# Gated delta rule layer: the first tile's turned keys and queries are copied before the first group's exponentials

**Profile.** How to read it: one execution, slowest core, us unless ns; L and a number is a source line. 1 busy time by engine, 2 the same in 40 slices (tenths; PEclk the granted TensorE clock), 3 DMA queues, 4 the chain that set the end, 5 groups by cost and what they waited for, 6 DMA issues and landing times.

```text
span 3855.2 us, 57422 instructions
## 1 busy us (share of the span) xinstructions
PE 3759.4 (98%) x22748; PEld 3285.7 (85%) x22748; DVE 2355.5 (61%) x3565; ACT 1366.8 (35%) x1980; POOL 253.4 (7%) x322
## 2 busy tenths in 40 slices
PE   7998999999999999999998999999999999999999
PEld 7987889998799985999987799888889588888687
DVE  5745577781477765786845578666634566661266
ACT  3322233331333334333322233544411344441143
POOL 0001300000000001000002200000000100000000
PEclk9999999999999999999998999999999999999999
DMA  8642076664376753766732177454621345463443
GB/s 278 234 154 90 5 246 232 228 222 148 133 240 212 243 176 119 248 228 219 236 104 82 52 238 244 164 204 150 205 77 50 115 164 196 164 207 115 163 164 109
DMA packets 453561, 660.96 MB, mean 171 GB/s; under 512 B 15288, under 2 KB 385299, under 8 KB 452904
## 3 DMA queue, kind: packets, MB, share of 16 engines
q1 hardware_dynamic: 432280, 579.48, 44.3%
q0 software_dynamic: 21072, 78.56, 6.4%
HBM read 656.94 MB, written 2.00 MB: 171 GB/s over the span
## 4 chain that ended last, share of the span: by engine, by line
PE 69%; DVE 3%; ACT 1%; issue 1%; POOL 0%; DMA 0%; POOLq 0%; DVEq 0%; ACTq 0%
PE ps L707 11%; PE ps L712 5%; PE ps L709 5%; PE ps L714 5%; PE ps L713 5%; PE ps L735 5%; PE ps L736 5%; PE ps L737 5%; PE ps L1029 4%; PE ps L2885 3%; PE ps L1201 2%; PE ps L2605 1%; PE ps L2608 1%; PE ps L2882 1%; PE ps L1237 1%; PE ps L1405 1%
## 5 line engine op out<-in xcount | busy, mean ns | idle before, releaser
L712 PE MATMUL ps<-parts 128*128 128x256 f32 x2816 | 802.4, 285 | 3.0 <-DVE parts L917 2.1
L713 PE MATMUL ps<-parts 128*128 128x256 f32 x2816 | 796.8, 283 | 0.0
L714 PE MATMUL ps<-parts 128*128 128x256 f32 x2816 | 796.7, 283 | 0.0
L627 DVE TENSOR_TENSOR parts<-ring,parts 128x2048 fp32r<-128x2048 f32 x286 | 654.9, 2292 | 155.3 <-ACT parts L616 145.7
L707 PE MATMUL ps<-parts 128*128 128x512 f32 x1760 | 626.2, 398 | 1.6 <-DVE parts L917 1.6
L616 ACT ACTIVATE parts<-ring 128x2048 fp32r<-128x2048 f32 x286 | 545.2, 1909 | 38.1 <-DMA ring<-in_ffn_w_out 38.0
L712 PEld LDWEIGHTS ps<-parts 128*128 128x128 f32 x2816 | 539.9, 192 | 7.7 <-issue 3.4
L713 PEld LDWEIGHTS ps<-parts 128*128 128x128 f32 x2816 | 540.0, 192 | 3.3
L714 PEld LDWEIGHTS ps<-parts 128*128 128x128 f32 x2816 | 540.0, 192 | 0.0
L709 PE MATMUL ps<-parts 128*128 128x256 f32 x1760 | 493.8, 281 | 0.0
L735 PE MATMUL ps<-parts 128*128 128x512 f32 x1144 | 448.5, 392 | 0.0
(11 more groups left out here) (438 smaller groups left out, 4605.3 us busy)
## 6 DMA issues: line engine op xcount, KB each, us to landing
ring<-in_ffn_w_gu SPq DMA_DIRECT2D x176, 1024.0 KB
ring<-in_ffn_w_in SPq DMA_DIRECT2D x110, 1024.0 KB
ring<-in_ffn_w_down SPq DMA_DIRECT2D x88, 1024.0 KB
ring<-in_ffn_w_out SPq DMA_DIRECT2D x55, 1024.0 KB
ring<-in_gdn_w_in SPq DMA_DIRECT2D x32, 1024.0 KB
arena<-in_w_mod POOLq DMA_DIRECT2D x24, 1024.0 KB, 5.6
xn<-in_w_mod POOLq DMA_DIRECT2D x24, 1024.0 KB, 5.7
arena<-in_w_mod POOLq DMA_DIRECT2D x48, 512.0 KB, 9.0
```

The costliest lines, as they stand in the source:

```text
L627: nc.vector.tensor_tensor(blocks(gu_lo[:, f % GU_SLOTS, :]), gu_raw(g, j), blocks(gu_hi[:, f % GU_SLOTS, :]), ALU.subtract).then_inc(gu_lo ...
L712: nc.tensor.matmul(dst, w_u[:, m, :], h_hi[:, k, :], start=(k == 0), stop=False)
L713: nc.tensor.matmul(dst, w_u[:, m, :], h_lo[:, k, :], start=False, stop=False)
L714: ins = nc.tensor.matmul(dst, w_l[:, m, :], h_hi[:, k, :], start=False, stop=(k == KD - 1))
```

**Starting point.**

| what | before |
|---|---|
| time, median of 3 runs | 3859.81 us (3850.92 to 3861.04) |
| the profiled execution's own time | 3856.85 us |
| its span in the profile | 3855.2 us |
| mean granted TensorE clock | 0.991 of full |
| TensorE matmul busy | 3759.4 us, 98% |
| VectorE busy | 2355.5 us, 61% |
| ScalarE busy | 1366.8 us, 35% |
| mean DMA rate | 171 GB/s |

**Reference program.**

```python
def gated_deltanet(h, w_in, conv_w, a_log, dt_bias, norm_g, w_out):
    proj = h @ w_in
    qkv = jax.nn.silu(causal_depthwise_conv(proj[..., :3 * GDN_DIM], conv_w))
    z = proj[..., 3 * GDN_DIM:4 * GDN_DIM]
    ...
    q = l2norm(q) * GDN_HEAD_DIM ** -0.5
    k = l2norm(k)
    beta = jax.nn.sigmoid(b_logit)
    g = -jnp.exp(a_log) * jax.nn.softplus(a + dt_bias)
    o = chunk_gated_delta_rule(q, k, v, g, beta)
    o = rmsnorm(o, norm_g) * jax.nn.silu(heads(z))
    return o.reshape(bsz, seq, GDN_DIM) @ w_out

def chunk_gated_delta_rule(q, k, v, g, beta):
    g_cum = jnp.cumsum(g, axis=-1)
    seg = g_cum[..., :, None] - g_cum[..., None, :]
    decay = jnp.where(incl, jnp.exp(jnp.where(incl, seg, 0.0)), 0.0)
    kk = jnp.einsum('bhnid,bhnjd->bhnij', k, k)
    ...
    qk = jnp.einsum('bhnid,bhnjd->bhnij', q, k) * decay
```

**Patch.** In ScalarE's program of the delta rule, the four copies of the first tile (`to_rows(0)`) now stand before the two exponentials of group 0 (`decay(0)`). Nothing else is changed; the instructions and their waits are the same.

```diff
@@ gdn_act @@
         act.wait_ge(gdn_gates, 6 * j + 5)
         nc.scalar.activation(g_kd, g_t2[:, 0:8], ACT.Exp)
         nc.scalar.activation(g_eg, g_gc, ACT.Exp).then_inc(gdn_gates, 1)
+        to_rows(0)
         decay(0)
-        to_rows(0)
         z_half(0)
         to_rows(1)
         table("natural_log_exp_and_others")
```

**Estimate beforehand.** TensorE was taken as the engine everything else waits for; 5.5 us saved at its waits minus 1 us for the clock gives 4.5 us off 3859.8 us. Predicted 3855 us, between 3849 and 3861 us 8 times in 10.

**After the run.** Run time stayed within half a per cent, down by 0.23%.

| what | before | after |
|---|---|---|
| time, median of 20 runs each | 3857.94 us (3848.91 to 3866.72) | 3847.78 us (3844.84 to 3855.19) |
| ratio to before, 95% interval | | 0.9977 (0.9971 to 0.9983) |
| the profiled execution's own time | 3856.85 us | 3845.16 us |
| its span | 3855.2 us | 3843.5 us |
| mean granted TensorE clock | 0.991 | 0.992 |

The kernel became faster by 0.23%: 10.2 us between the medians, 8.9 us by the ratio (6.6 to 11.2 us). The forecast of 3855 us had the direction; the gain is twice the 4.5 us that its sum gave. The median of 3847.8 us lies 1.2 us under the low end of 3849 us; the ratio applied to the 3859.8 us that were known then gives 3850.9 us, inside it.

A forecast was written before the change was run, and what follows sets the result against it.

The forecast's parts named there:

- the 4.5 us that its sum gave: Whole kernel: 5.5 us saved at the waits minus 1 us given back through the clock, out of 3859.8 us.
- the wait for the copies sets TensorE's pace: First tile's turns, before z(2): TensorE idles 3.03 us for ScalarE's copies; copies first leave about 0.3 us of it.
- 5.5 us less: Four waits of TensorE for ScalarE's copies, 6.6 us in total over two layers: saving of about 5.5 us.
- the later exponentials cost nothing: Group 0 on ScalarE: exponentials come about 0.6 us later, near 344.3 us, and nobody needs them soon.
- the low clock might give back 0.5 us a layer: z(2), at granted 0.86: if the low stretch ends at the same moment, moved-up work loses an estimated 0.5 us a layer.
- The rival in the prediction: Stages behind: shifted work meets the clock gate later, one more low stretch, ending near 3864 us; no chance of its own given.

**Why the prediction had the direction and half of the size.**

Two names first: the turns are TensorE's transposes of the first tile's keys and queries, in four batches, and z(2) is the third part of the projection z, matmuls that TensorE runs right behind them.

The main cause of the measured gain: TensorE, on which everything else waits here, no longer stands idle for 3.03 us in each of the two delta rule layers, waiting for ScalarE's copies of the turned keys and queries behind two exponentials. This gives 5.6 us for the waits themselves (3.03 to 0.25 us, twice). An estimated 4 us more come with a higher clock: the low stretch that followed the idle time is gone from the trace in both layers, and the mean granted clock rose from 0.9902 (65 executions) to 0.9914 (20 executions).

- **That the wait for the copies sets TensorE's pace, and would shrink to about 0.3 us: right.** It is 0.25 us in both layers, 1.0 us for all four such waits against 6.6 us, where 5.5 us less had been forecast. Putting only the two copies ahead that TensorE waits for gave the same trace (span 3843.6 against 3843.5 us), with a median 2 us higher (3849.83 against 3847.78 us; the intervals of the ratios overlap).
- **That the later exponentials cost nothing: right.** The first starts 345.40 - 342.44 = 2.96 us behind the first turn instead of 2.38 us, and ScalarE still waits 4.21 us for TensorE afterwards.
- **That the low clock might give back 0.5 us a layer: this is the step that failed, and its sign is wrong.** The 0.5 us had no working behind them. The step took the low stretch in z(2), 0.86 granted over 347 to 355 us, for something that stands at a fixed moment and into which the work would move. The stretch came out of the wait. In finer windows the kernel before has 3.0 us with TensorE idle, and then a granted 0.50 in the head of z(2), in layer 0 and in layer 3. Without the idle time the clock is 1.00 through the stretch, z(2) takes 7.07 us instead of 8.23 and 9.06 us, and the two layers' stretches, from the first turn to the first instruction behind the delta rule's four groups, are shorter by 4.39 and 5.55 us, 9.94 us in all: 4.4 us more than the waits alone.
- **Shown by experiment:** a wait of 3.63 us put into the changed kernel ahead of z(2) brought the clock down to 0.50 to 0.62 and cost 17 us for 7.3 us of idle time. The same wait with TensorE busy on spare matmuls, at the same moment of the order, left z(2) at 7.17 us and took 8 us less (3857.3 against 3865.2 us; ratios to before 1.0000, 0.9991 to 1.0009, and 1.0022, 1.0014 to 1.0031), at a mean clock of 0.9911 against 0.9892.
- **How much of the measured gain is clock: an estimated 4 us.** The ratio leaves 8.9 - 5.6 = 3.3 us beyond the waits (1.0 to 5.6 us), and the traces 4.4 us. The mean clock rose by 0.0012, and in the kernel before 0.001 goes with 3.6 us (eleven executions at 0.989 took 3862.0 us, nine at 0.992 took 3851.2 us), which gives about 4 us (3 to 6).
- **Not settled is why filling the wait of the kernel before did not bring these 4 us.** With twelve spare matmuls in each of the two waits the clock stayed at full behind them, and the two layers' stretches were 4.4 us shorter. But the time stayed at 1.0000 of before (0.9992 to 1.0009), 0.8 us between the medians, and the mean clock rose only from 0.9903 to 0.9907 (by 0.0010 at most). So a part of what was gained on the spot, by the estimate most of it, was not kept over the whole. A lower clock from 376 to 400 us in the profiled execution (0.72 and 0.86, against 0.86 and 1.00 before) shows where a part can go. One trace of each does not tell whether the filling caused it.
- **Not settled is which activity counts against the gap.** All the gaps stand next to turns. Sixteen spare turns in the 3.63 us wait, in place of the sixteen spare matmuls, let the clock fall again (z(2) 8.86 us in both layers, 3862.47 us), but they were through in half the time and left 1.89 us idle.

The rival in the prediction, that the moved work meets the clock at its low level later and ends near 3864 us, did not happen: between the two layers the traces before and after agree within 0.1 us, and the mean clock over all executions is higher than before.

On such variation from place to place and run to run, the Trainium skill, page "TensorE: Matmul & The Clock Gate", section "What's actually happening", says that TensorE's clock is gated by how busy it has lately been, by a monitor that runs freely and is not reset when a kernel starts. These runs agree: with a wait of 1.72 us put ahead of z(2) in the changed kernel, the same in both layers, z(2) took 7.17 us in layer 0 and 8.86 us in layer 3 of one execution.

**What to carry to other kernels.**

An idle gap on the bounding TensorE is to be read together with the granted clock just behind it, in short windows of the profile: if the clock is low there, the gap's price is its length plus the slow instructions behind it, and closing it can return both. In an engine that runs in order, copies that free a PSUM bank for a waiting producer belong ahead of work that nobody needs yet; only as many of them as the producer waits for have to move. A clock gain seen on the spot in one trace is not yet a gain of the whole: it needs the timed runs, and their mean clocks show how much of a difference goes with the clock.

**What the runs showed of the hardware that was not expected.**

- 3.4 us of idle time (twice 1.72) cost 7 us over the changed kernel's median, 7.3 us (twice 3.63) cost 17 us. With sixteen spare matmuls in each of the 3.63 us waits the kernel took 9.5 us over that median, for 7.6 us by which z(2) starts later.
- Sixteen spare 128x128 turns of a float32 constant took 1.91 us, sixteen matmuls of the same shape 3.74 us; the profile has 16 and 32 records for them.
- The 65 executions of the kernel before do not spread evenly: 40 stand at a mean clock of 0.990, around 3858.1 us, nine at 0.992, around 3851.2 us, and only four at 0.991. A single execution can so lie 7 us from the usual time, as much as the whole effect studied here.
